# The first two pages of keys fetched before the last addition of squares, three pages scored in the first head, whole first inputs, and two broadcast rows spread by TensorE

### What is the reference?

```python
z = rmsnorm(h, g_mix) @ w_in              # 2048 -> q | k | v | u | v_g, 1024 columns each
o = rmsnorm(attend(q, k, v, lam), g_sub) * (1.0 - lam_init)     # differential attention, 8 heads
gv = rmsnorm(gelu(z_g), g_v)
mixed = einsum('gts,bnsgc->bntgc', tril(w_s), gvp) + b_s.T[None, None, :, :, None]
h = h + concat([o, gelu(z_u) * mixed]) @ w_out
h = h + square(relu(rmsnorm(h, g_ffn) @ w_up)) @ w_down         # 2048 -> 8192 -> 2048
gate = sigmoid(rmsnorm(h, g_ple) @ w_ple_gate)
h = h + (p_i @ w_ple_proj) * gate
y = rmsnorm(h, g_final)
# the sample row of a core gathers its keys and values by page:
k_past = k_pool[page_table]; v_past = v_pool[page_table]        # 32 pages of 128 rows each
```

### What was edited?

The gathers of the first two pages stand ahead of GpSimd's last addition, behind the wait for the row numbers and no longer behind the last but one u unit; the other four of the first six stay where they were. The first head scores three pages and the last one five (two and six before). The ring begins at place 1, so that the three slots that it becomes come free behind other pages, and the table of slots and SyncE's order follow (v unit 4's slab ahead of wide slab 1). GpSimd multiplies even pages from 4 on instead of odd ones from 3 on. The inputs of the core's chunk and the first slab are each read by one whole transfer, with the gains behind the inputs. b_row and g_final are read once into one partition; TensorE multiplies them with a row of ones, and ScalarE copies the spread row back.

```diff
--- before.py
+++ after.py
@@ -94,7 +94,7 @@
 
 def wide_slots():
 
-    order = [SLOT_DEAD, SLOT_PAGES + 2, SLOT_PAGES, SLOT_PAGES + 1, SLOT_WT, SLOT_LOW]
+    order = [SLOT_DEAD, SLOT_PAGES, SLOT_PAGES + 1, SLOT_PAGES + 2, SLOT_WT, SLOT_LOW]
     order += SLOTS_OF_UNITS[OUT0 - SLOT_PAGES:]
     held = list(order)
 
@@ -140,7 +140,7 @@
 
     order = [(PAGE_K, g) for g in range(NPG)]
     order += [(PAGE_V, g) for g in range(NPG)]
-    return [(kind, g, n % RING) for n, (kind, g) in enumerate(order)]
+    return [(kind, g, (n + 1) % RING) for n, (kind, g) in enumerate(order)]
 
 
 FETCHES = page_fetches()
@@ -162,13 +162,13 @@
     return next((FETCHES[n][:2] for n in range(i - 1, -1, -1) if FETCHES[n][2] == FETCHES[i][2]), None)
 
 
-POOLED = tuple(range(3, NPG, 2))
+POOLED = tuple(range(4, NPG, 2))
 TIMES_BEHIND = {FETCHES[g + 3][:2]: g for g in POOLED}
 
 
 def pieces_before(g):
 
-    h, second = (g + 2) // 4, g % 4 == 1
+    h, second = (g + 1) // 4, g % 4 == 2
     return min(2 * h + (4 if second else 3), 2 * H)
 
 PAGE_PLACE_ENDS = [max(g for kind, g, place in FETCHES if kind == PAGE_V and place // 2 == i) for i in range(3)]
@@ -207,6 +207,9 @@
 
 LATE = len(WIDE) - 2
 
+
+G_SPREAD_AT = OUTS + 10
+
 PIECE_K = 2
 PIECES_PER_SLAB = SLAB_K // PIECE_K
 W_RING = 3
@@ -268,7 +271,7 @@
     return e if e < OUTS else e % 2 * 2
 
 
-PAGES_IN_HEAD = (2, 4, 4, 4, 4, 4, 4, 6)
+PAGES_IN_HEAD = (3, 4, 4, 4, 4, 4, 4, 5)
 
 PAIRS_IN_GATES = (0, 0, 0, 0, 0, 0, 0, 0)
 PAIRS_IN_SUMS = (1, 1, 1, 1, 1, 1, 1, 1, 1, 1, 1, 1, 1, 1, 1, 1)
@@ -482,9 +485,9 @@
 
         slab_in = [sem(f"slab_in{s}") for s in range(SLOTS)]
         group_done = sem("group_done")
-        chunk_in = [sem(f"chunk_in{s}") for s in range(2)]
+        chunk_in = sem("chunk_in")
         lam_in = sem("lam_in")
-        first_half_in, gains_in, const_in = sem("first_half_in"), sem("gains_in"), sem("const_in")
+        gains_in, const_in = sem("gains_in"), sem("const_in")
         gate_const_in = sem("gate_const_in")
         table_in = sem("table_in")
         x_rest_in = [sem(f"x_rest_in{s}") for s in range(X_PARTS)]
@@ -521,6 +524,8 @@
         gv_turned, gv_nat = sem("gv_turned"), sem("gv_nat")
         gv_ss_done, gv_root, gv_step = sem("gv_ss_done"), sem("gv_root"), sem("gv_step")
         ws_ready, mixed = sem("ws_ready"), sem("mixed")
+        b_spread, b_row_ready = sem("b_spread"), sem("b_row_ready")
+        g_spread, g_final_ready = sem("g_spread"), sem("g_final_ready")
         gate_part, u_gelu, gate_ready = sem("gate_part"), sem("u_gelu"), sem("gate_ready")
         on_sq, on_ss, on_root, on_step, attn_ready = (sem("on_sq"), sem("on_ss"), sem("on_root"), sem("on_step"),
                                                       sem("attn_ready"))
@@ -625,12 +630,9 @@
             def rest(i):
                 sp.dma_start(x_rest[:, x_part(i), :], t_in["x_rest"][:, x_part(i), :]).then_inc(x_rest_in[i], 16)
 
+            sp.dma_start(x_chunk[:, :, :], t_in["x_chunk"]).then_inc(chunk_in, 16)
             sp.dma_start(gains[:, :], t_in["gains"]).then_inc(gains_in, 16)
-            sp.dma_start(x_chunk[:, half(0), :], t_in["x_chunk"][:, half(0), :]).then_inc(chunk_in[0], 16)
-            sp.dma_start(slot[0][:, 0:HALF_K * P], slab_source(0)[:, 0:HALF_K * P]).then_inc(first_half_in, 16)
-            sp.dma_start(x_chunk[:, half(1), :], t_in["x_chunk"][:, half(1), :]).then_inc(chunk_in[1], 16)
-            sp.dma_start(slot[0][:, HALF_K * P:], slab_source(0)[:, HALF_K * P:]).then_inc(slab_in[0], 16)
-            for s in range(1, K0):
+            for s in range(K0):
                 slab(s)
                 if s in REST_BEHIND:
                     rest(REST_BEHIND.index(s))
@@ -640,8 +642,8 @@
             slab(OUT0)
             slab(V0 + 2)
             slab(V0 + 3)
+            slab(V0 + 4)
             slab(OUT0 + 1)
-            slab(V0 + 4)
             slab(OUT0 + 2)
             slab(OUT0 + 3)
             slab(OUT0 + 4)
@@ -670,7 +672,7 @@
                     sp.dma_start(wp[:, :, :], t_in["w_proj"]).then_inc(wp_in, 16)
 
                     sp.wait_ge(attn_ready, NORMS)
-                    sp.dma_start(g_final[:, :], t_in["g_final"].to_broadcast([TO, D])).then_inc(g_final_in, 16)
+                    sp.dma_start(g_final[0:1, :], t_in["g_final"]).then_inc(g_final_in, 16)
             for j in range(OUTS - 1):
 
                 sp.wait_ge(y_ready, j + 1)
@@ -705,7 +707,7 @@
                 pool.wait_ge(pool_set, 8 + m)
                 pool.memset(halves[m * HD:(m + 1) * HD, m, :], 1.0).then_inc(pool_set, 1)
 
-            pool.wait_ge(chunk_in[1], 16)
+            pool.wait_ge(chunk_in, 16)
             pool.dma_start(table[0:1, :], t_in["table"]).then_inc(table_in, 16)
             pool.dma_start(lam_rows[:, :, :], t_in["lam"].to_broadcast([P, 4, HD])).then_inc(lam_in, 16)
 
@@ -746,14 +748,15 @@
                     width //= 2
                 if i % 2:
                     add(x_sq[:, (i - 1) * PART_K, :], x_sq[:, (i - 1) * PART_K, :], x_sq[:, i * PART_K, :])
+            pool.wait_ge(rows_ready, 1)
             pool.wait_ge(rest_step, steps)
+            for kind, g, _ in FETCHES[:2]:
+                fetch(kind, g)
             pool.tensor_tensor(sumsq[:, TC:T], x_sq[:, 0, :], x_sq[:, KT // 2, :], ALU.add).then_inc(rest_summed, 1)
-
-            pool.wait_ge(rows_ready, 1)
 
             pool.wait_ge(rest_summed, 1)
             pool.wait_ge(group_done, E_K - 1)
-            for kind, g, _ in FETCHES[:RING]:
+            for kind, g, _ in FETCHES[2:RING]:
                 fetch(kind, g)
             for to, name in ((dist, "dist"), (tri, "tri")):
                 pool.dma_start(to[:, :], t_in[name]).then_inc(const_in, 16)
@@ -795,14 +798,10 @@
                 bank = take_banks(group)[0]
                 if s == Q0:
                     pe.wait_ge(chunk_scaled, 1)
-                    pe.wait_ge(first_half_in, 16)
-                    w = slot[0][:, :].rearrange("p (k n) -> p k n", n=P)
-                else:
-                    w = take_slab(s)
+                w = take_slab(s)
                 for k in range(KT):
                     if s == Q0 and k == HALF_K:
                         pe.wait_ge(chunk_scaled, 2)
-                        take_slab(s)
                     if s == V0 and k % SLAB_K == 0:
 
                         pe.wait_ge(acc_left, E_X + k + SLAB_K)
@@ -971,6 +970,12 @@
             for ft in range(KT):
                 sum_inputs(ft)
                 weigh_pairs(PAIRS_IN_SUMS[ft])
+                if ft == 3:
+
+                    pe.wait_ge(gate_const_in, 16 * GATE_CONSTS)
+                    pe.wait_ge(max_ready, 1)
+                    pe.matmul(ps_o, ones[0:1, :], b_row[0:1, :, :].rearrange("p g n -> p (g n)"),
+                              start=True, stop=True).then_inc(b_spread, 1)
                 i, f = ft // SLAB_K, ft % SLAB_K
                 if f == SLAB_K - 1 and i < 2:
 
@@ -1069,7 +1074,7 @@
                             pe.wait_ge(wp_in, 16)
                             pe.wait_ge(p_own_in, 16)
 
-                            pe.wait_ge(seq_done, 1)
+                            pe.wait_ge(g_final_ready, OUTS)
                         for k in range(PKT):
                             pe.matmul(proj[j][0:TO, :], p_own[:, k, :], wp[:, k, j * BANK:(j + 1) * BANK],
                                       start=(k == 0), stop=(k == PKT - 1))
@@ -1109,7 +1114,19 @@
                     ins = turn(bank[:, k * TO:(k + 1) * TO], src[:, k * P:(k + 1) * P], TO)
                 ins.then_inc(turned_done, 1)
 
+            def spread_g_final():
+
+                pe.wait_ge(g_final_in, 16)
+                pe.wait_ge(res_ready, OUTS)
+                pe.wait_ge(seq_done, 1)
+                pe.wait_ge(b_row_ready, 1)
+                for j in range(OUTS):
+                    pe.matmul(proj[j][0:TO, :], ones[0:1, 0:TO], g_final[0:1, j * BANK:(j + 1) * BANK],
+                              start=True, stop=True).then_inc(g_spread, 1)
+
             for m in range(PIECES):
+                if m == FIRST_PIECE[G_SPREAD_AT]:
+                    spread_g_final()
                 wide_piece(m)
                 if m == 0:
                     pair_sums(PAIRS - 1)
@@ -1128,8 +1145,8 @@
             def root(dst, src, n, width):
                 return act.activation(dst, src, ACT.Sqrt, bias=eps[0:n, :], scale=1.0 / width)
 
+            act.wait_ge(chunk_in, 16)
             for i in range(2):
-                act.wait_ge(chunk_in[i], 16)
                 act.activation(chunk_sq[:, half(i), :], x_chunk[:, half(i), :], ACT.Square).then_inc(chunk_squared, 1)
 
             act.wait_ge(chunk_scaled, 2)
@@ -1251,7 +1268,7 @@
 
                     act.wait_ge(group_done, E_GV + 4)
                     act.dma_start(ws_t[:, :, :], t_in["ws_t"]).then_inc(gate_const_in, 16)
-                    act.dma_start(b_row[:, :, :], t_in["b_own"].to_broadcast([P, G, OWN])
+                    act.dma_start(b_row[0:1, :, :], t_in["b_own"]
```

(14 more changed lines are left out.)

### What did one profiled run look like?

One profiled execution on the slowest core, in us unless ns is written; L12 is line 12 of the kernel. 1 busy time (PEld: TensorE's weight loads), 2 busy tenths in 40 slices (PEclk: granted clock), 3 DMA queues, 4 the chain that ended last, 5 costly groups with the idle time before them and its releaser, 6 DMA issues.

```text
span 822.0 us, 10883 instructions; the slowest of 8 cores (816.0 to 822.0 us)
## 1 busy us (share of the span) xinstructions
PE 778.4 (95%) x4333; PEld 535.2 (65%) x4333; DVE 591.7 (72%) x682; ACT 434.5 (53%) x527; POOL 156.5 (19%) x127
## 2 busy tenths in 40 slices
PE   7999999999979999999998999999999999999885
PEld 7998989999845698565554555555555554555443
DVE  3466689894523245999886878888778787787796
ACT  2333122202312122888885677677666666666785
POOL 2156467681135300000110111101000000000000
PEclk9999999999999999999999999999999999999998
DMA  8999987889998999999999999999999999999991
GB/s 249 330 328 327 306 255 248 259 245 317 301 335 262 302 334 336 325 337 339 329 339 318 344 343 345 331 336 348 343 335 332 338 344 336 330 342 341 338 346 42
DMA packets 41526, 257.68 MB, mean 313 GB/s; under 512 B 5006, under 2 KB 5134, under 8 KB 15234
## 3 DMA queue, kind: packets, MB, share of 16 engines
q1 hardware_dynamic: 31638, 222.34, 80.9%
q0 software_dynamic: 9472, 33.99, 13.0%
q10 hardware_dynamic: 366, 0.66, 0.3%
HBM read 255.90 MB, written 1.07 MB: 313 GB/s over the span
## 4 chain that ended last, share of the span: by engine, by line
DMA 41%; PE 27%; DVE 14%; ACT 4%; issue 3%; POOL 2%; DVEq 0%; ACTq 0%; POOLq 0%
DMA weight_slot<-wide 20%; DMA weight_slot_keys<-wide 16%; PE acc L1088 14%; PE acc L809 7%; DVE w_lo L1814 4%; PE acc L885 4%; DVE s_raw L1626 3%; DMA page<-cache_v,rows 3%; DVE w_lo_more L1814 2%; DVE page L1624 2%; DMA page<-cache_k,rows 2%; ACT w_hi L1306 2%; PE ps_on L906 2%; POOL page L728 1%; DVE w_lo L1549 1%
## 5 line engine op out<-in xcount | busy, mean ns | idle before, releaser
L1814 DVE TENSOR_TENSOR w_lo<-weight_slot,w_hi 128x1024 fp32r<-128x1024 f32 x94 | 112.5, 1221 | 32.5 <-ACT w_hi L1306 31.7
L1306 ACT ACTIVATE w_hi<-weight_slot 128x1024 fp32r<-128x1024 f32 x94 | 97.5, 1057 | 54.4 <-DMA weight_slot<-wide 50.0
L1088 PE MATMUL acc<-w_hi,in_hi 128*65 128x512 f32 x288 | 115.3, 400 | 8.6 <-DVE w_lo L1814 7.9
L1088 PE MATMUL acc<-w_hi,in_lo 128*65 128x512 f32 x288 | 113.7, 395 | 0.0
L1088 PE MATMUL acc<-w_lo,in_hi 128*65 128x512 f32 x288 | 113.1, 393 | 0.0
L1088 PE MATMUL acc<-w_hi,hid_hi 128*65 128x512 f32 x192 | 78.9, 411 | 6.6 <-DVE w_lo L1814 6.2
L1088 PE MATMUL acc<-w_hi,hid_lo 128*65 128x512 f32 x192 | 75.6, 394 | 0.0
L1088 PE MATMUL acc<-w_lo,hid_hi 128*65 128x512 f32 x192 | 75.5, 393 | 0.0
L772 POOL TENSOR_TENSOR relu_sq<-relu 65x512 f32<-65x512 f32 x16 | 22.2, 1390 | 268.3 <-ACT relu L1393 268.3
L809 PE MATMUL acc<-x_chunk,weight_slot 128*128 128x129 f32 x544 | 64.8, 279 | 6.9 <-DMA weight_slot<-w_in 5.9
L809 PEld LDWEIGHTS acc<-x_chunk,weight_slot 128*128 128x128 f32 x544 | 63.1, 194 | 8.6 <-DVE x_chunk L1466 4.4
(11 more groups left out here) (294 smaller groups left out, 1583.8 us busy)
## 6 DMA issues: line engine op xcount, KB each, us to landing
weight_slot<-wide SPq DMA_DIRECT2D x63, 1024.0 KB, 18.0
weight_slot_pages<-wide SPq DMA_DIRECT2D x30, 1024.0 KB, 17.4
weight_slot<-w_in SPq DMA_DIRECT2D x27, 1024.0 KB, 10.7
weight_slot_dead<-wide SPq DMA_DIRECT2D x22, 1024.0 KB, 18.0
weight_slot_sums<-wide SPq DMA_DIRECT2D x22, 1024.0 KB, 17.7
weight_slot_keys<-wide SPq DMA_DIRECT2D x21, 1024.0 KB, 18.0
weight_slot_mix<-w_in SPq DMA_DIRECT2D x7, 1024.0 KB, 10.9
x_rest<-x_rest SPq DMA_DIRECT2D x4, 770.0 KB, 12.7
```

What stands on the lines that cost most here:

```text
L1088: ins = pe.matmul(acc[0:TO, bank, :], x[:, t, :], w[:, k * BANK:(k + 1) * BANK], start=(m == FIRST_PIECE[e] and k == 0 and ins is None), s ...
L1306: act.activation(wide_hi(m), slot[slot_of(s)][:, at:at + PIECE], ACT.Copy).then_inc(whi_done, 1)
L1814: dve.tensor_tensor(wide_lo(m), slot[slot_of(s)][:, at:at + PIECE], wide_hi(m).bitcast(F32), ALU.subtract).then_inc(wlo_done, 1)
```

### How fast was the old version?

| | |
|---|---|
| time, median of 3 runs | 847.69 us (831.91 to 853.45) |
| profiled execution, device time | 823.81 us |
| its span on the slowest core | 822.0 us (816.0 to 822.0 over the cores) |
| busy: PE, DVE, ACT, POOL | 778.4, 591.7, 434.5, 156.5 us |
| moved by DMA | 257.68 MB, mean 313 GB/s |
| chain that ended last | DMA 41%, PE 27%, DVE 14%, ACT 4% |

### Did it help?

The edit hardly moved the run time (+0.29%).

The changed kernel took 834.69 us (median of 14 runs, 831.88 to 850.69) beside 844.5 us for the kernel before (14 runs, 830.93 to 868.54). Both medians hold runs that the chip disturbed; undisturbed runs alone give the ratio 1.0029, 95% interval 1.0016 to 1.0043: slower by about 2.4 us. In a second set, beside parts of the change, the ratio was 1.0063 (1.0044 to 1.0082). So the change costs 0.3 to 0.6 per cent; the two intervals do not overlap, and why the size differs between the sets is open.

The account below looks back on a forecast made before the run. DMA bounds the end, full from 400 us; TensorE's pace sets slot release between the keys and there. Minus 1.6, minus 0.3, plus 0.8 and minus 0.5 gave about minus 1.6 us: forecast 845 us, between 826 and 855.

Parts of the forecast that it names:

- What bounds the kernel: From 400 us DMA share is 1.00 at 339 GB/s; between the keys and there TensorE's pace sets when slots come free.
- The ring: First page slot issued at 285.93 us instead of 280.17, v slab no longer behind it: between minus 2 and plus 2 us.
- The counter-case: Late start and late page slot carry through to full DMA: plus 3 and plus 5.7 us less 1.9, about 854 us.
- The bytes: g_final 0.52 MB less, 1.6 us off the end; b_row 0.26 MB less where DMA has gaps, counted 0.3 us.
- The start: First unit begins around 14 us, not 10.22, ending 1 to 2 us later; partly caught up: plus 0.5 to 1 us.
- The earlier gathers and the page moved from the last head to the first: They help VectorE; at the end of the keys, minus 0.5 us.
- VectorE's slack over 50 us: VectorE has 9 us of slack in 50 where TensorE has 0.4, as ground for the earlier gathers and moved page.
- The sum's minus 1.6 us: Whole kernel: minus 1.6, minus 0.3, plus 0.8, minus 0.5, about minus 1.6 us, a fifth of a per cent.

### Why was the prediction wrong?

The forecast was minus 1.6 us; measured were plus 2.4 us (ratio 1.0029, 1.0016 to 1.0043), and plus 5.2 us of 824 in a second set (1.0063).

The main cause is the release of the three page slots. The ring of six page places becomes three slots of two places. TensorE uses value pages in pairs. With the ring begun at place 0, every pair lies inside one slot, and the slots come free after three successive pairs of pages. Begun at place 1, every pair straddles two slots: the first and the second slot come free one pair later, the second now together with the third, after the very last pair. On core 6 of the kernel before, the page slots were refilled at 279.0, 284.8 and 288.8 us; with this ring alone changed, at 284.8, 288.7 and about 289.1 us. SyncE's queue, which is in order, issued one slab at 271.8 us (v unit 4's, which before went out at 279.4) and nothing more until 284.8 us. The DMA engines ran dry: busy share 0.62 from 280 to 290 us where it had been 0.97, and in the mean of eight cores they lost 3.7 us between 260 and 300 us. From 300 us on they are full to the end, so what was not moved then is moved at the end. Shown from three sides: the ring alone, added to the kernel before, gave 1.0043 (1.0015 to 1.0071); the later waits alone, with all places as before, 1.0060 (1.0020 to 1.0101, four runs); and the kernel with every other part of the change, but the ring of before and the addition first, 0.9982 (0.9958 to 1.0005), 5.4 us under the same kernel with the ring of after (1.0048). All three cases move v unit 4's slab in the queue together with the release; that move alone was not tested.

Point by point:

- **What bounds the kernel: right.** DMA share 1.00 and 338 GB/s from 400 us on, before and after; only bytes left out or moved earlier shorten it.
- **The ring, "about even, between minus 2 and plus 2 us": this is the step that failed.** The prediction saw the first page slot move from 280 to 286 us and set it off against v unit 4's slab, which no longer waits behind it. It weighed one issue against another, and did not ask whether anything was left in the queue between them. The mean DMA share of eight cores from 280 to 290 us fell from 0.98 to 0.61 with the ring alone. It also missed that the second slot comes free a pair later too, 4.0 us. The counter-case, a late page slot that carries through at 5.7 us, was named and was the truth in kind; 3.5 to 5 us is its size (0.43 and 0.60 per cent of 824).
- **The bytes: right in amount.** 0.78 MB was reckoned and 0.79 MB is gone (257.68 to 256.89). The gain of 1.9 us is not seen: with both rows read broadcast again the ratio was 1.0058, against 1.0063 with them spread, and each interval is 0.2 per cent to either side. The prediction put the products that spread the rows where TensorE waits for slabs anyway. For g_final this did no harm, since it stands where the DMA engines are full. The product for b_row took 1.9 us (mean of eight cores) near 236 us, in the value stage, where TensorE sets the pace, and the first page slot went out at 288.2 us with the rows spread and at 284.6 us with them broadcast. So the gain was probably lost there; b_row was not tested alone.
- **The start, forecast at plus 0.5 to 1 us: not there.** The first unit began 1.9 to 2.2 us later (about 12 for 9.9 us, mean of eight cores) and not at 14 us, and the u units ended between 0.6 us later and 0.6 us earlier over two executions. With the halves back they ended no earlier, and the ratio was 1.0071. So the slabs' arrival, and not the start, seems to set that end.
- **The earlier gathers and the page moved from the last head to the first, forecast at minus 0.5 us: wrong sign.** The prediction argued with VectorE's slack over 50 us. The wait is a local one. With the addition first, TensorE waited 2.0 to 3.7 us near 116 us for the first head's weights from VectorE (mean of eight cores 2.6 us, and 0.8 us before), and the keys ended 2.0 us later than before. That the third page in the first head is what makes VectorE late there is argued, since the page was not moved by itself.
- **The moved addition was not noticed as a cost.** TensorE needs it ahead of the keys, and behind two gathers of 1.0 us each it comes about 2 us later; TensorE waited up to 3.1 us for it. But that wait stands in place of most of the one at 116 us (2.7 us for the two together, against 2.6 us for the later one alone once the addition stood first; 0.8 us in the kernel before). The waits cost more than their length: in the second set's trace of the changed kernel the clock granted to TensorE was 1.2 GHz in place of 2.4 for 3.4 to 6.8 us on four cores, from 79 to 80.5 us on, right behind waits of 2.2 to 3.1 us for this addition. In the kernel before it did not fall between 70 and 130 us on any core. In the changed kernel GpSimd (core 3: start, duration, what, idle before) and TensorE read:

```profile
...
73.46 1.02 POOL L718 DMA_INDIRECT page<-cache_k,rows  x1 [0.86 <-POOL x_sq L739]
74.75 0.95 POOL L718 DMA_INDIRECT page<-cache_k,rows  x1 [0.27 <-issue]
75.72 1.00 POOL L755 TENSOR_TENSOR sumsq<-x_sq 128x385 f32<-128x385 f32 x1
...
```

```profile
...
76.77 0.92 PE L844 MATMUL ps_s<-sumsq,ones 128*128 128x385 f32 x2 [1.63 <-POOL sumsq L755]
...
```

The range, 826 to 855 us, held the time only because it was set by the spread of the runs. The sum's minus 1.6 us from 847.69 is 846.1 us, not the 845 that was forecast. With the ring of before and the addition first the rest of the change measured minus 1.5 us (0.9982, interval up to 1.0005), near the sum's minus 1.6, but that is luck: apart from the bytes its terms were off, in both directions.

### What carries over to other kernels?

Where a buffer changes its role, count the unit of release: if the consumer frees things in pairs and a shift by one makes the pairs straddle the new buffers, buffers are freed by a later pair and two of them can come free at once. Where a product is added to save bytes, look at what its engine does at that very place: it is free only where that engine waits. Where an in-order queue feeds a saturated DMA, list its issues with their times and ask in every gap whether the bytes still queued last until the next one; the compute engine can be busy throughout and hide the hole. And a wait taken away early is worth only as much as the next wait behind it does not take back, so look at both before pricing it.

### What did the runs show of the hardware?

Where g_final was spread by products of one row, TensorE's granted clock fell behind them. In the kernel with the addition first, core 0 ran them from 491.75 to 495.40 us, busy without a gap:

```profile
...
491.75 1.93 PE L1124 MATMUL acc<-g_final,ones 1*65 1x512 f32 x4
493.52 1.88 PE L1124 MATMUL ps_on<-g_final,ones 1*65 1x512 f32 x4
```

From about 495 us the granted clock was 1.2 GHz for 3.4 us, 2.4 GHz on both sides; in the changed kernel of the second set it fell so in seven of eight cores, for 3.4 to 6.8 us, between 486 and 505 us, and in none there with the rows broadcast. It does not fall every time: with the first inputs in halves again and the rows still spread, it fell there in five of eight cores. The Trainium skill, TensorE: Matmul & The Clock Gate, Part 1: The HAM clock gate, says that the throttled state is the default and that activity releases it. The trace agrees that there is such a lower state, and it has it right behind 3.65 us in which TensorE was busy throughout with one-row products. The fall cost nothing that could be measured here, since the DMA engines were full (340 GB/s in that stretch).
